# Where a norm's sum over partitions stands between two weight units of a two-layer decoder step

## The chip, the cores and the metric

The kernel runs on one core of one Trainium2 chip. The metric is the device time of one execution in microseconds (us), median of several runs.

## The reference

One inference step of a two-layer decoder on 256 prompt tokens and 32 sample tokens (8 requests of 4), width 1024. The part that the change touches is the feed-forward block, which stands at the start and the end of each layer:

```python
def rms_norm(x, g):
    xf = x.astype(jnp.float32)
    y = xf * lax.rsqrt(jnp.mean(xf * xf, axis=-1, keepdims=True) + EPS)
    return (y * g.astype(jnp.float32)).astype(x.dtype)
...
def swiglu_ffn(x, w_in, w_out):
    gate, up = jnp.split(x @ w_in, 2, axis=-1)
    return (jax.nn.silu(gate) * up) @ w_out
...
    x = x + 0.5 * swiglu_ffn(rms_norm(x, p['ln_ffn1']), p['w_ffn1_in'], p['w_ffn1_out'])
    y, new_pool, new_conv, k, v = mixer_groups(rms_norm(x, p['ln_mix']), pos0, pool_buf, conv_buf, past_k, past_v, p)
    x = x + y
    x = x + memory_attend(rms_norm(x, p['ln_cross']), mk, mv, p)
    x = x + 0.5 * swiglu_ffn(rms_norm(x, p['ln_ffn2']), p['w_ffn2_in'], p['w_ffn2_out'])
```

Everything is float32, with `D_MODEL` 1024 and `D_FF` 2816. The prompt and the sample tokens share the weights and go through the dense products together, as 288 columns.

## The kernel before

The program is written out by hand for each engine, with semaphores between them. Activations lie with the model dimension on the partitions: `x_residual` is 8 chunks of 128 rows by 288 tokens. A dense product streams weights in *units* of 128 x 2048 elements (1 MB), two buffers deep. For each unit, SyncE (SP) fetches the raw weights (it waits until VectorE is done with the unit two earlier), ScalarE rounds them in two halves to a short float format (`w_hi`, line 799), VectorE subtracts to get the rest (`w_lo`, line 1096), and TensorE does three matmuls for each of 8 chunks and two output columns (`w_hi` with `h_hi`, `w_hi` with `h_lo`, `w_lo` with `h_hi`, line 1620): 48 matmuls of 128 x 288 per unit. TensorE waits for each half of a unit's low part with `lo_ready`.

The tokens are rounded in the same way, into `h_hi` (ScalarE) and `h_lo` (VectorE), unnormalised but with the gain in. The norm's factor per token is applied behind the product: the squares of the 8 chunks are taken by ScalarE (`x_squares`, line 834), added up pairwise by VectorE (`squares_sum`, m = 1, 2, 3, line 1096), summed over the partitions by two matmuls with a matrix of ones (`norm`, TensorE, line 1620, into the tile `fixed`), then ScalarE takes the square root (line 839) and VectorE the reciprocal (line 1152) into `norm_r`.

There are four *dense stages* `f1in` and `f2in` in time order: the start and the end of layer 0, the start and the end of layer 1. Each has 22 units; a unit gives one gate chunk and one up chunk, in one of two accumulators (`pairs`, by turns). Per unit, VectorE scales both with `norm_r` (`gate_up <- pairs, norm_r`), which frees the accumulator, ScalarE takes the silu of the gate (line 850), VectorE multiplies and splits the product in `g_hi` and `g_lo`. The first two units (`pair_in(FIRST)`) are written ahead of a loop over the rest. I number the units 0, 1, 2, ... in a stage. In `pair_in`, ScalarE and VectorE each take the split of unit j+1 first, then the scaling and silu of unit j:

```python
                def pair_in(i):
                    for j in range(2):
                        split(L, i, u0 + j + 1)
                        if i is FIRST and j == 0:
                            norm_root(L, 3 * which)
                        dve.drain()
                        pair = acc(L, t0 + j, i)
```

so VectorE does unit 1's low part, then the norm's reciprocal, then the scaling of unit 0 and its product, then unit 2's low part; ScalarE rounds unit 2 only behind the silu of unit 0. Ahead of the stage stands `norm_in(L, n, 3)`: the low part of the last two token chunks and the last sum of squares. In the program's first stage these are written out apart, all sums behind the token chunks.

Of the kernel before, what the change touches and what calls it, by code (L numbers as in the profile page):

```python
# [94 lines left out]
UNITS, TURNS = {}, {}  # L95
# [14 lines left out]
FIRST = 0  # L110
# [46 lines left out]
def trunk_kernel(nc, a, o):  # L157

    with ExitStack() as ctx:
# [934 lines left out]
        def _(dve):  # L1094
# [6 lines left out]
            def split(L, i, u, halves=range(2)):  # L1101

                n = chunks_of(u) * 128
                for half in halves:
                    dve.wait_ge(hi_ready, half_value(L, i, u, half))
                    for s in parts(u, half, n):
                        last = tt(laid_out(w_lo, L, u, s), loaded(raw, L, u, s), laid_out(w_hi, L, u, s).bitcast(F32), ALU.subtract)
                    last.then_inc(lo_ready, 1)
# [19 lines left out]
            def norm_in(L, n, m):  # L1128

                rows_lo(L, n, m)  # L1130
                if m > 0:
                    squares_sum(L, n, m)

            def rows_lo(L, n, m):
# [14 lines left out]
            def norm_root(L, n):  # L1149

                dve.wait_ge(root_ready, L * 4 + n + 1)
                dve.reciprocal(norm_r[:, :], norm_r[:, :])  # L1152
                dve.drain()
# [18 lines left out]
            def ffn(L, which, fin, fout):  # L1172
                u0, t0 = UNITS[fin], TURNS[fin][0]

                def pair_in(i):
                    for j in range(2):
                        split(L, i, u0 + j + 1)
                        if i is FIRST and j == 0:
                            norm_root(L, 3 * which)
                        dve.drain()  # L1180
                        pair = acc(L, t0 + j, i)
                        scaled(gate_up[:, :, :], pair[:, :, 0:T]).then_inc(gate_scaled, 1)
                        free(dve.drain())
                        dve.wait_ge(silu_ready, L * (2 * KF) + i * 2 + (which * KF + j + 1))
                        tt(gate_up[:, 1, :], gate_up[:, 0, :], gate_up[:, 1, :], ALU.mult)
                        dve.drain()
                        m = i * 2 + j
                        hi, lo = (g[:, m, :] if i is FIRST else g[:, bass.ds(m, 1), :].rearrange("p o t -> p (o t)") for g in (g_hi, g_lo))
                        dve.tensor_copy(hi, gate_up[:, 1, :])
                        dve.drain()  # L1190
                        tt(lo, gate_up[:, 1, :], hi.bitcast(F32), ALU.subtract).then_inc(g_ready, 1)

                pair_in(FIRST)
                with dve.Fori(1, KF // 2) as i:
                    pair_in(i)
                after = (L, 1) if fout == "f1out" else (L + 1, 0)
                for m in range(4):
                    for n in range(3 * m + 1, 3 * m + 4):
                        if n < 12 or fout == "f1out":
                            split(L, 0, UNITS[fout] + n)  # L1200
                        elif L + 1 < DEPTH:
                            split(L + 1, 0, 0)
                        if m > 0 and n == 3 * m + 1:
                            if after[0] < DEPTH:
                                norm_in(*after, m - 1)
                            else:
                                final_rows(m - 1)
                        if L == 0 and fout == "f1out" and n == 2:
                            memory_scaled()
                        if L == 0 and fout == "f1out" and n == 5:  # L1210
                            memory_taken()
                    if m < 3 or after[0] < DEPTH:
                        residual(L, TURNS[fout][m], m, 0.5)
                if after[0] < DEPTH:
                    norm_in(*after, 3)
                else:
                    last_rows(L)
# [58 lines left out]
            for L in range(DEPTH):  # L1276
                if L == 0:
                    split(L, 0, 0, (1,))
                    for m in range(2, 4):
                        rows_lo(L, 0, m)  # L1280
                    for m in range(1, 4):
                        squares_sum(L, 0, m)
                ffn(L, 0, "f1in", "f1out")

# [9 lines left out]
                pair = acc(L, TURNS["state_in"][0])  # L1294
# [48 lines left out]
                pair = acc(L, TURNS["q"][0])  # L1343
# [4 lines left out]
                pair = acc(L, TURNS["k"][0])  # L1348
                scaled(z[:, QUADS + 2:QUADS + 4, :], M[:, 0:2, 0:T]).then_inc(keys_scaled, 1)
                free(scaled(z[:, QUADS:QUADS + 2, :], pair[:, :, 0:T]))  # L1350
                pair = win(6)
# [37 lines left out]
                for j in range(2):  # L1389
                    pair = acc(L, TURNS["att_s"][j])  # L1390
# [52 lines left out]
                pair = acc(L, TURNS["pool"][0])  # L1443
# [10 lines left out]
                pair = acc(L, TURNS["state_out"][0])  # L1454
# [4 lines left out]
                for j in range(2):  # L1459
                    pair = acc(L, TURNS["att_o"][j])  # L1460
# [4 lines left out]
                pair = acc(L, TURNS["pw"][0])  # L1465
# [22 lines left out]
                for n in range(4):  # L1488
# [8 lines left out]
                    pair = acc(L, TURNS["cq"][n])  # L1497
# [20 lines left out]
                for n in range(4):  # L1518
                    split(L, 0, UNITS["ckv"] + n + 1)
                    if n == 0:  # L1520
# [3 lines left out]
                        for j in range(2):  # L1524
                            dve.wait_ge(cq_spread, L * 2 + j + 1)
                            for e in range(2):
                                for d in range(2):
                                    k = 4 * j + 2 * e + d
# [5 lines left out]
                    for b in (2 * n, 2 * n + 1) if n > 0 else ():  # L1534
                        for half in range(2):
                            pair = acc(L, TURNS["mem_k"][2 * b + half])
# [25 lines left out]
                for j in range(2):  # L1562
                    pair = acc(L, TURNS["mkt"][j])
# [6 lines left out]
                for j in range(2):  # L1570
                    pair = acc(L, TURNS["cx_s"][j])
# [14 lines left out]
                for j in range(2):  # L1586
                    pair = acc(L, TURNS["cx_pt"][j])
# [30 lines left out]
        def _(pe):  # L1618
# [8 lines left out]
            def unit(L, i, u, pair, rhs, first=True, last=True, nk=8, k0=0, tokens=T, wait=None):  # L1627

                for k in range(nk):
                    if k % (nk // 2) == 0:  # L1630
                        pe.wait_ge(lo_ready, half_value(L, i, u, k // (nk // 2)) + 4)
                    if wait is not None:
                        wait(k0 + k)
                    r_hi, r_lo = rhs(k0 + k)
                    for m in range(2):
                        s = slice((2 * k + m) * P, (2 * k + m + 1) * P)
                        out = pair[:, m, 0:tokens]
                        mm(out, w_hi[:, slot(L, u), s], r_hi, first and k == 0, False)
                        mm(out, w_hi[:, slot(L, u), s], r_lo, False, False)
                        ins = mm(out, w_lo[:, slot(L, u), s], r_hi, False, last and k == nk - 1)  # L1640
                return ins.then_inc(acc_ready if last else unit_used, 1)

            def norm(L, n):

                pe.wait_ge(sq_summed, L * 4 + n + 1)
                for k in range(2):
                    ins = mm(M[:, STAT, 0:T], ones[:, :], x_squares[:, k, :], k == 0, k == 1)
                ins.then_inc(stat_ready, 1)
# [4 lines left out]
            def h_wait(L, n):  # L1653
                return lambda k: pe.wait_ge(h_ready, L * 32 + 8 * n + k + 1)

            def ffn(L, which, n, fin, fout):
                def pair_in(i):
                    for j in range(2):
                        pair = take(L, TURNS[fin][j], i)
                        unit(L, i, UNITS[fin] + j, pair, h, wait=h_wait(L, n))  # L1660
                        if i is FIRST and j == 0:
                            norm(L, n)

                pair_in(FIRST)
                with pe.Fori(1, KF // 2) as i:
                    pair_in(i)
                for m in range(4):
                    pair = take(L, TURNS[fout][m])
                    for q, nk in enumerate(OUT_PARTS):
                        if q == 2 and m == 3 and fout == "f2out" and L + 1 == DEPTH:  # L1670
                            last_unit(L, pair, nk, 8 * q)
                            continue
                        unit(L, 0, UNITS[fout] + 3 * m + q, pair, lambda k: (g_hi[:, k, :], g_lo[:, k, :]),
                                   q == 0, q == 2, nk, 8 * q,
                                   wait=(lambda k: pe.wait_ge(g_ready, L * (2 * KF) + which * KF + k + 1)) if m == 0 else None)
                        if q == 0 and m > 0 and fout == "f2out" and L + 1 == DEPTH:
                            final_turn(L, m - 1)
                        if q == 0 and m == 1 and fout == "f1out" and L == 0:
                            memory_turn()
# [56 lines left out]
            for at_n, n in enumerate(START_ORDER):  # L1736
# [10 lines left out]
                else:  # L1747
# [4 lines left out]
                    for e in range(2):  # L1752
                        k = 2 * n + e
# [5 lines left out]
            for L in range(DEPTH):  # L1759
                ffn(L, 0, 0, "f1in", "f1out")  # L1760

                pair = take(L, TURNS["state_in"][0])
# [60 lines left out]
                pair = take(L, TURNS["q"][0])  # L1823
# [3 lines left out]
                pair = take(L, TURNS["k"][0])  # L1827
# [104 lines left out]
                pair = take(L, TURNS["pool"][0])  # L1932
# [8 lines left out]
                pair = take(L, TURNS["state_out"][0])  # L1941
# [26 lines left out]
                for j in range(2):  # L1968
                    pair = take(L, TURNS["att_o"][j])
# [212 lines left out]
```

## Time and profile before

| what | value |
|---|---|
| median of 3 runs (lowest, highest) | 1436.9 us (1436.71, 1438.44) |
| the profiled execution, its own time | 1437.73 us |
| span of the profiled execution | 1436.0 us |
| TensorE matmuls, busy | 1413.5 us (98%) |
| VectorE, busy | 890.2 us (62%) |
| ScalarE, busy | 603.1 us (42%) |
| TensorE clock granted, of full speed | 1.00 in the whole span |
| DMA, mean rate over the span | 186 GB/s |

The span is the time from the first to the last instruction in the trace; the execution's own time is 1.7 us longer. Busy times of different engines overlap. A matmul's busy time is modelled and overlaps the next one's, so the distance between starts is the better measure of TensorE's pace.

### The profile page before, as it was taken

To read this page: it belongs to the slowest core of one execution; us is meant where nothing else is said; L and a number is where in the kernel's file an instruction comes from. 1 tells how busy PE (TensorE), PEld (TensorE's weight loads), DVE (VectorE), ACT (ScalarE), POOL (GpSimd) and SP (SyncE) were. 2 spreads that over 40 slices of the span, in tenths; PEclk is the share of its full clock that TensorE was granted. 3 is DMA by queue.
4 is the path that set the end of the run, shared out by engine and by line. 5 is a ranking of instruction groups with operands and counts; after the bars stand their busy time and mean duration, and the time that the engine had idled before them with its cause. 6 is when DMAs were issued, how large, how long until landed. Compare 5 with 4: busy or idle time off the path is not lost.

```text
span 1436.0 us, 28324 instructions
## 1 busy us (share of the span) xinstructions
PE 1413.5 (98%) x11162; PEld 1335.8 (93%) x11162; DVE 890.2 (62%) x1248; ACT 603.1 (42%) x861; POOL 119.4 (8%) x173
## 2 busy tenths in 40 slices
PE   7999999999999999999999999999999999999999
PEld 7999999979977899999999999998698779999998
DVE  6666656746656576665466664577466565766643
ACT  5333434444544353333343333343555424433332
POOL 0000500331011020000000000024100110000000
PEclk9999999999999999999999999999999999999999
DMA  6656745665476776565555655464665775555543
GB/s 182 176 162 184 260 156 179 177 221 196 149 269 229 263 194 172 157 175 162 168 165 154 173 170 167 162 182 155 218 204 194 265 267 195 153 159 162 168 162 114
DMA packets 301998, 266.39 MB, mean 186 GB/s; under 512 B 8278, under 2 KB 270232, under 8 KB 301882
## 3 DMA queue, kind: packets, MB, share of 16 engines
q1 hardware_dynamic: 287650, 217.95, 50.1%
q0 software_dynamic: 14096, 47.18, 9.4%
q8 instruction: 61, 1.00, 0.3%
q14 instruction: 23, 0.19, 0.0%
q10 hardware_dynamic: 168, 0.07, 0.0%
HBM read 254.88 MB, written 8.56 MB: 183 GB/s over the span
## 4 chain that ended last, share of the span: by engine, by line
PE 91%; DVE 3%; DMA 2%; ACT 1%; SPq 1%; issue 1%; DVEq 0%; ACTq 0%; POOLq 0%
PE pairs L1620 75%; PE fixed L1620 12%; PE pairs L1708 3%; DMA mem_v<-in_cache_mem_v 1%; SPq L526 1%; DMA att_kv<-in_cache_att_k 1%; DVE norm_r L1152 1%; PE fixed L1708 1%; SPq L518 0%; DVE w_lo L1096 0%; DMA param_rows<-in_ln_ffn 0%; DVE gate_up L1096 0%; DVE cq_rms L1523 0%; ACT h_hi L830 0%; ACT w_hi L799 0%
## 5 line engine op out<-in xcount | busy, mean ns | idle before, releaser
L1096 DVE TENSOR_TENSOR w_lo<-raw_weights,w_hi 128x1024 fp32r<-128x1024 f32 (+2 forms) x404 | 451.9, 1161 | 133.6 <-ACT w_hi L799 132.7
L1620 PE MATMUL pairs<-h_hi,w_hi 128*128 128x288 f32 x1760 | 520.5, 296 | 1.0 <-DVE w_lo L1096 0.7
L1620 PE MATMUL pairs<-h_lo,w_hi 128*128 128x288 f32 x1760 | 521.0, 296 | 0.0
L1620 PE MATMUL pairs<-h_hi,w_lo 128*128 128x288 f32 x1760 | 518.6, 295 | 0.0
L799 ACT ACTIVATE w_hi<-raw_weights 128x1024 fp32r<-128x1024 f32 (+2 forms) x404 | 383.3, 999 | 270.9 <-PE pairs L1620 221.6
L1620 PEld LDWEIGHTS pairs<-h_hi,w_hi 128*128 128x128 f32 x1760 | 331.2, 188 | 3.9 <-DVE w_lo L1096 1.9
L1620 PEld LDWEIGHTS pairs<-h_lo,w_hi 128*128 128x128 f32 x1760 | 331.0, 188 | 0.4
L1620 PEld LDWEIGHTS pairs<-h_hi,w_lo 128*128 128x128 f32 x1760 | 331.0, 188 | 0.0
L1620 PE MATMUL pairs<-g_lo,w_hi 128*128 128x288 f32 x704 | 208.4, 296 | 0.0
L1620 PE MATMUL pairs<-g_hi,w_lo 128*128 128x288 f32 x704 | 207.5, 295 | 0.0
L1620 PE MATMUL pairs<-g_hi,w_hi 128*128 128x288 f32 x704 | 206.9, 294 | 0.0
L850 ACT ACTIVATE gate_up<-gate_up 128x288 f32<-128x288 f32 x88 | 39.2, 445 | 329.4 <-DVE gate_up L1096 329.4
L1620 PEld LDWEIGHTS pairs<-g_hi,w_hi 128*128 128x128 f32 x704 | 132.5, 188 | 0.0
L1620 PEld LDWEIGHTS pairs<-g_lo,w_hi 128*128 128x128 f32 x704 | 132.3, 188 | 0.0
L1620 PEld LDWEIGHTS pairs<-g_hi,w_lo 128*128 128x128 f32 x704 | 132.3, 188 | 0.0
L1096 DVE TENSOR_TENSOR gate_up<-pairs,norm_r 128x576 f32<-128x576 f32 x88 | 66.7, 758 | 94.2 <-PE pairs L1620 93.0
L1620 PE MATMUL pairs<-y_hi,w_hi 128*128 128x288 f32 x256 | 76.3, 298 | 0.0
L1620 PE MATMUL pairs<-y_lo,w_hi 128*128 128x288 f32 x256 | 75.7, 296 | 0.0
L1620 PE MATMUL pairs<-y_hi,w_lo 128*128 128x288 f32 x256 | 75.3, 294 | 0.0
L1096 DVE TENSOR_TENSOR gate_up<-gate_up 128x288 f32<-128x288 f32 x88 | 40.4, 459 | 45.0 <-ACT gate_up L850 45.0
L571 POOL DMA_DIRECT2D conv_shifted<-conv_ext x32 | 16.9, 538 | 512.7 <-DVE conv_ext L1328 428.1
L1099 DVE SCALAR_TENSOR_TENSOR x_residual<-pairs,x_residual 128x576 f32<-128x576 f32 (+1 forms) x33 | 24.4, 739 | 48.5 <-PE pairs L1620 48.3
(300 smaller groups left out, 1494.4 us busy)
## 6 DMA issues: line engine op xcount, KB each, us to landing
raw_weights<-in_w_ffn_in SPq DMA_DIRECT2D x174, 512.0 KB
raw_weights<-in_w_ffn_out SPq DMA_DIRECT2D x32, 1024.0 KB
raw_weights<-in_w_in SPq DMA_DIRECT2D x18, 1024.0 KB
mem_kv<-in_cache_mem_k POOLq DMA_DIRECT2D x16, 1024.0 KB, 5.4
raw_weights<-in_w_ckv SPq DMA_DIRECT2D x16, 1024.0 KB
raw_weights<-in_w_ffn_out SPq DMA_DIRECT2D x16, 768.0 KB
raw_weights<-in_w_out SPq DMA_DIRECT2D x8, 1024.0 KB
raw_weights<-in_w_cq SPq DMA_DIRECT2D x8, 1024.0 KB
```

The costliest lines, as they stand in the source:

```text
L526: eng.dma_start(tile[:, c, :], cache[L, bass.ds(which, 1), :, :, :].rearrange("o p h d -> p (o h d)")).then_inc(kv_sem(False, n), 16)
L571: eng.dma_start(dst, cxt[k * LANES:(k + 1) * LANES, :, s:s + n]).then_inc(shifted_landed, 16)
L799: return act.activation(out, in_, ACT.Copy)
L850: act.activation(gate_up[:, 0, :], gate_up[:, 0, :], ACT.Silu).then_inc(silu_ready, 1)
L1096: return dve.tensor_tensor(out, in0, in1, op)
L1099: return dve.scalar_tensor_tensor(out, in0, scalar, in1, op0, op1)
L1152: dve.reciprocal(norm_r[:, :], norm_r[:, :])
L1620: return pe.matmul(out, lhsT, rhs, start=start, stop=stop, **kw)
L1708: return pe.transpose(out, in_, ident[0:n, 0:n])
```

## The change

On TensorE, `norm` is taken inside unit 1 of each dense stage's first pair, ahead of the unit's fourth chunk, and no longer between unit 0 and unit 1. On VectorE, the last sum of squares of a dense stage's norm leaves `norm_in` (and the written-out start) and stands between the two halves of unit 1's low part. The norms of the mixer and the cross attention keep their place.

```diff
--- before.py
+++ after.py
@@ -1128,7 +1128,7 @@
             def norm_in(L, n, m):
 
                 rows_lo(L, n, m)
-                if m > 0:
+                if 0 < m < 3 or (m == 3 and n in (1, 2)):
                     squares_sum(L, n, m)
 
             def rows_lo(L, n, m):
@@ -1174,9 +1174,13 @@
 
                 def pair_in(i):
                     for j in range(2):
-                        split(L, i, u0 + j + 1)
                         if i is FIRST and j == 0:
+                            split(L, i, u0 + 1, (0,))
+                            squares_sum(L, 3 * which, 3)
+                            split(L, i, u0 + 1, (1,))
                             norm_root(L, 3 * which)
+                        else:
+                            split(L, i, u0 + j + 1)
                         dve.drain()
                         pair = acc(L, t0 + j, i)
                         scaled(gate_up[:, :, :], pair[:, :, 0:T]).then_inc(gate_scaled, 1)
@@ -1278,7 +1282,7 @@
                     split(L, 0, 0, (1,))
                     for m in range(2, 4):
                         rows_lo(L, 0, m)
-                    for m in range(1, 4):
+                    for m in range(1, 3):
                         squares_sum(L, 0, m)
                 ffn(L, 0, "f1in", "f1out")
 
@@ -1657,9 +1661,13 @@
                 def pair_in(i):
                     for j in range(2):
                         pair = take(L, TURNS[fin][j], i)
-                        unit(L, i, UNITS[fin] + j, pair, h, wait=h_wait(L, n))
-                        if i is FIRST and j == 0:
-                            norm(L, n)
+                        def rows_ready_then_norm(k, j=j):
+
+                            h_wait(L, n)(k)
+                            if j == 1 and k == 3:
+                                norm(L, n)
+
+                        unit(L, i, UNITS[fin] + j, pair, h, wait=rows_ready_then_norm if i is FIRST else h_wait(L, n))
 
                 pair_in(FIRST)
                 with pe.Fori(1, KF // 2) as i:
```

The order of instructions on TensorE at the border of unit 0 and unit 1, first dense stage (`h_` and `w_` are the halves of tokens and weights, `fixed` the norm's sum), before:

```order
L1620 MATMUL pairs<-h_lo,w_hi 128x288
L1620 MATMUL pairs<-h_hi,w_lo 128x288
L1620 MATMUL fixed<-x_squares,ones 128x288 [waits sq_summed]
L1620 MATMUL fixed<-x_squares,ones 128x288
L1620 MATMUL pairs<-h_hi,w_hi 128x288 [waits h_ready,lo_ready,acc_free]
L1620 MATMUL pairs<-h_lo,w_hi 128x288
```

and after the change:

```order
L1624 MATMUL pairs<-h_lo,w_hi 128x288
L1624 MATMUL pairs<-h_hi,w_lo 128x288
L1624 MATMUL pairs<-h_hi,w_hi 128x288 [waits h_ready,lo_ready,acc_free]
L1624 MATMUL pairs<-h_lo,w_hi 128x288
L1624 MATMUL pairs<-h_hi,w_lo 128x288
```

The norm's two matmuls are gone from the border: unit 1 begins right behind unit 0. They stand again inside unit 1, behind 18 of its matmuls, of which the last three are shown:

```order
L1624 MATMUL pairs<-h_hi,w_hi 128x288
L1624 MATMUL pairs<-h_lo,w_hi 128x288
L1624 MATMUL pairs<-h_hi,w_lo 128x288
L1624 MATMUL fixed<-x_squares,ones 128x288 [waits sq_summed,h_ready]
L1624 MATMUL fixed<-x_squares,ones 128x288
L1624 MATMUL pairs<-h_hi,w_hi 128x288
L1624 MATMUL pairs<-h_lo,w_hi 128x288
```

The wait for the last sum of squares (`sq_summed`) now stands in the middle of a unit. The next place is VectorE at the start of the third dense stage, between the last token chunks (`h_lo`) and the scaling of unit 0; before:

```order
L1099 SCALAR_TENSOR_TENSOR h_lo<-x_residual,params_all,h_hi 128x288 [waits x_rounded] x2
L1096 TENSOR_TENSOR x_squares<-x_squares 128x576 [waits sq_ready]
L1096 TENSOR_TENSOR w_lo<-raw_weights,w_hi 128x1024 [waits hi_ready] x2
L1152 RECIPROCAL norm_r<-norm_r 128x288 [waits root_ready]
L1096 TENSOR_TENSOR gate_up<-pairs,norm_r 128x576 [waits acc_ready]
```

and after:

```order
L1099 SCALAR_TENSOR_TENSOR h_lo<-x_residual,params_all,h_hi 128x288 [waits x_rounded] x2
L1096 TENSOR_TENSOR w_lo<-raw_weights,w_hi 128x1024 [waits hi_ready]
L1096 TENSOR_TENSOR x_squares<-x_squares 128x576 [waits sq_ready]
L1096 TENSOR_TENSOR w_lo<-raw_weights,w_hi 128x1024 [waits hi_ready]
L1152 RECIPROCAL norm_r<-norm_r 128x288 [waits root_ready]
L1096 TENSOR_TENSOR gate_up<-pairs,norm_r 128x576 [waits acc_ready]
```

The last sum moved from ahead of unit 1's low part to between its two halves. The same at the first dense stage, where all three sums stand behind the token chunks; before:

```order
L1099 SCALAR_TENSOR_TENSOR h_lo<-x_residual,params_all,h_hi 128x288 [waits x_rounded] x4
L1096 TENSOR_TENSOR x_squares<-x_squares 128x576 [waits sq_ready] x3
L1096 TENSOR_TENSOR w_lo<-raw_weights,w_hi 128x1024 [waits hi_ready] x2
L1152 RECIPROCAL norm_r<-norm_r 128x288 [waits root_ready]
L1096 TENSOR_TENSOR gate_up<-pairs,norm_r 128x576 [waits acc_ready]
```

and after:

```order
L1099 SCALAR_TENSOR_TENSOR h_lo<-x_residual,params_all,h_hi 128x288 [waits x_rounded] x4
L1096 TENSOR_TENSOR x_squares<-x_squares 128x576 [waits sq_ready] x2
L1096 TENSOR_TENSOR w_lo<-raw_weights,w_hi 128x1024 [waits hi_ready]
L1096 TENSOR_TENSOR x_squares<-x_squares 128x576 [waits sq_ready]
L1096 TENSOR_TENSOR w_lo<-raw_weights,w_hi 128x1024 [waits hi_ready]
L1152 RECIPROCAL norm_r<-norm_r 128x288 [waits root_ready]
L1096 TENSOR_TENSOR gate_up<-pairs,norm_r 128x576 [waits acc_ready]
```

Here the third sum alone has moved. Nothing moves on ScalarE or in the DMA queues.

## Rows read from the trace of the kernel before

**Rows 1.** The page's chain that ended last, by engine.
```profile
PE 91%; DVE 3%; DMA 2%; ACT 1%; SPq 1%; issue 1%; DVEq 0%; ACTq 0%; POOLq 0%
```

**Rows 2.** That chain in order of time: start us, us, what.
```profile
519.66 0.98 PE fixed L1620 x4
...
527.18 203.38 PE pairs L1620 x1536
730.56 0.98 PE fixed L1620 x4
...
738.02 197.02 PE pairs L1620 x1488
```

**Rows 3.** Timeline, TensorE, third dense stage: start us, us, engine and line, instruction.
```profile
730.39 1.13 PE L1620 MATMUL fixed<-x_squares,ones 128*128 128x288 f32 x4
...
737.58 0.29 PE L1620 MATMUL pairs<-h_hi,w_lo 128*128 128x288 f32 x1
738.02 0.41 PE L1620 MATMUL pairs<-h_hi,w_hi 128*128 128x288 f32 x1
```

**Rows 4.** Timeline, VectorE, third dense stage; idle time ahead and its releaser in brackets.
```profile
726.60 0.76 DVE L1096 TENSOR_TENSOR x_squares<-x_squares 128x576 f32<-128x576 f32 x1
727.54 2.36 DVE L1096 TENSOR_TENSOR w_lo<-raw_weights,w_hi 128x1024 fp32r<-128x1024 f32 x2 [0.19 <-ACT w_hi L799]
732.10 1.95 DVE L1152 RECIPROCAL norm_r<-norm_r 128x288 f32<-128x288 f32 x1 [2.19 <-ACT norm_r L839]
734.18 0.76 DVE L1096 TENSOR_TENSOR gate_up<-pairs,norm_r 128x576 f32<-128x576 f32 x1
...
736.74 2.36 DVE L1096 TENSOR_TENSOR w_lo<-raw_weights,w_hi 128x1024 fp32r<-128x1024 f32 x2
...
741.76 2.35 DVE L1096 TENSOR_TENSOR w_lo<-raw_weights,w_hi 128x1024 fp32r<-128x1024 f32 x2
```

**Rows 5.** Timeline, ScalarE, third dense stage.
```profile
731.57 0.50 ACT L839 ACTIVATE norm_r<-fixed,small 128x288 f32<-128x288 f32 x1 [1.81 <-PE fixed L1620]
...
734.97 0.45 ACT L850 ACTIVATE gate_up<-gate_up 128x288 f32<-128x288 f32 x1 [1.60 <-DVE gate_up L1096]
735.32 1.99 ACT L799 ACTIVATE w_hi<-raw_weights 128x1024 fp32r<-128x1024 f32 x2
```

**Rows 6.** TensorE's waits, whole program: us in total, times, longest us.
```profile
PE pairs L1708 <- DMA att_kv<-in_cache_att_k: 3.0, 4, 1.3
...
PE pairs L1620 <- DVE w_lo L1096: 0.7, 2, 0.5
```

**Rows 7.** Timeline, TensorE, first dense stage.
```profile
20.32 1.24 PE L1620 MATMUL fixed<-x_squares,ones 128*128 128x288 f32 x4 [0.32 <-DVE x_squares L1096]
21.50 0.37 PE L1620 MATMUL pairs<-h_hi,w_hi 128*128 128x288 f32 x1
...
28.62 0.40 PE L1620 MATMUL pairs<-h_hi,w_hi 128*128 128x288 f32 x1 [0.51 <-DVE w_lo L1096]
```

**Rows 8.** Timeline, VectorE and ScalarE, first dense stage.
```profile
17.84 2.42 DVE L1096 TENSOR_TENSOR x_squares<-x_squares 128x576 f32<-128x576 f32 x3
...
18.86 1.99 ACT L799 ACTIVATE w_hi<-raw_weights 128x1024 fp32r<-128x1024 f32 x2
...
20.18 2.35 DVE L1096 TENSOR_TENSOR w_lo<-raw_weights,w_hi 128x1024 fp32r<-128x1024 f32 x2
...
20.87 1.28 ACT L839 ACT_TABLE_LOAD   x1
...
22.16 0.50 ACT L839 ACTIVATE norm_r<-fixed,small 128x288 f32<-128x288 f32 x1
```

**Rows 9.** Timeline, TensorE, program's start.
```profile
7.93 0.41 PE L1708 MATMUL fixed<-shape_consts,param_rows 40*128 40x40 f32 x2 [7.93 <-DMA param_rows<-in_ln_ffn]
...
13.64 0.44 PE L1620 MATMUL pairs<-h_hi,w_hi 128*128 128x288 f32 x1
13.88 0.34 PE L1620 MATMUL pairs<-h_lo,w_hi 128*128 128x288 f32 x1
```

## Prediction

> **What bounds the kernel now.** I read the chain of work that ended last first. TensorE holds 91% of it, VectorE 3% [rows 1]: the time is TensorE's instruction stream, plus the few places where it waits for another engine. So the question is only whether the change makes TensorE wait more or less.
>
> Next the same chain in order of time, at the dense stages' starts. Of the four, three (the second half of layer 0 and both of layer 1) show one picture [rows 2]: the norm's two ones-matmuls begin at 519.66 in the second stage and 730.56 in the third, and the next place where TensorE's stream is broken, the first matmul of unit 2, comes at 527.18 and 738.02, that is 7.52 and 7.46 us later. The fourth stage repeats the third, so the pattern stands three times. Between them lie the norm itself (0.98 us) and unit 1 (48 matmuls). The long piece behind the break gives the pace: 203.38 us for 1536 matmuls, 0.1324 us each, so 48 take 6.36 and the norm with unit 1 takes 7.34. TensorE is thus only 0.1 to 0.2 us behind at the break by these rows, and 0.31 us by its own timeline: the last matmul of unit 1 starts at 737.58 and the next would at 737.71, but starts at 738.02 [rows 2, 3].
>
> What it waits for is in VectorE's and ScalarE's timelines of that stage [rows 4, 5]. The norm starts at 730.39 (the chain counts from the end of the piece ahead, 730.56) [rows 3]. Then, one after the other: square root at 731.57, reciprocal at 732.10 (1.95 us), scaling at 734.18 (0.76), silu at 734.97 (0.45), rounding of unit 2's weights at 735.32, their low part at 736.74 (a pair of halves in 2.36, so the first half is done at 737.92), and the first matmul of unit 2 at 738.02. None of these has slack: ScalarE's program puts unit 2's rounding behind the silu of unit 0, VectorE's puts unit 2's low part behind the product with that silu. The chain from norm to unit 2 is 7.63 us, TensorE's own work over the same stretch about 7.3. The list of TensorE's waits says the same in small: for the weights' low part only 0.7 us over the whole program [rows 6].
>
> The wait that the change could take away would be TensorE waiting for the last sum of squares. In that stage this sum runs from 726.60 to 727.36 [rows 4], 3 us before the norm needs it. Only the first stage shows such a wait, 0.32 us ahead of the norm at 20.32 [rows 7].
>
> **The change, part by part.**
>
> *The norm's matmuls move behind 18 matmuls of unit 1.* They are the same two instructions on the same operands, so TensorE's own work is unchanged (0.98 us, taken inside a unit instead of between two). But everything behind the sum starts 18 × 0.1324 = 2.38 us later [rows 2], and the chain has no slack to give, so the first matmul of unit 2 is 2.38 us later while TensorE has reached it at the old time. In the third stage: 740.40 instead of 738.02, and TensorE waits 2.7 us there instead of 0.3. Three such stages: 7.14 us. What is late next: unit 3. Its low part starts a fixed 5 us behind unit 2's, and TensorE needs it 6.36 us behind unit 2's first matmul, so the delay is paid once per stage and neither grows nor shrinks. Behind that, every transfer TensorE later waits for (cached pages, memory values) is issued after weights were used or after scores and values were done, so it moves along and absorbs nothing.
>
> *The last sum moves between the two low-part halves of unit 1.* In the third stage VectorE's first half starts at 727.54, after an idle 0.19 us in which it waited for ScalarE's rounding [rows 4], so taking the 0.76 us sum out from ahead of it does not bring the half forward; the second and fourth go the same way. Sum and second half then end about 0.76 us later, at 730.66 instead of 729.90. TensorE wants the second half only at its 25th matmul of unit 1, after 733; the sum, done at 729.5, is wanted at about 732.8. Both are hidden. What queues behind them on VectorE is the reciprocal, which now waits for the later root anyway: its idle time ahead goes from 2.19 to about 3.8 us. SP waits for the second half before it issues unit 3's weights, so these are requested 0.76 us later, and wanted 2.38 us later: no cost. If that cover failed, the price would be 0.76 us a stage.
>
> *The first stage.* Here the new order does bring something. Three sums run from 17.84, and the low part of unit 1 starts behind them at 20.18; its first half is ready at about 21.36 and unit 1 starts at 21.50 [rows 7, 8]. With one sum fewer ahead, VectorE is free at about 19.5, ScalarE's first half (begun at 18.86, two in 1.99) is there at about 19.9, the low part at about 21.1, and unit 1 starts at about 21.2: 0.3 us earlier, and without the norm ahead of it. But the norm comes 18 matmuls later, at 21.2 + 2.38 + 0.1 = 23.7. From norm to square root is 1.18 us in the third stage (730.39 to 731.57), which makes 24.9 against 22.16 before, where a table load that began at 20.87 and took 1.28 held it [rows 8]. So the chain is 2.7 us late, and unit 2's first matmul, at 28.62 before [rows 7], comes at 31.3. Bounds: 2.4, if the first half comes no earlier but the table load's hold is all given back, to 3.0, if it comes 0.3 us later than I think.
>
> **The sum.** 3 × 2.38 + 2.7 = 9.8 us. The bounds per stage are 2.1 (the switch to the norm's matmuls costs 0.3 us less inside a unit than between two) and 2.7 (0.3 more), the first stage 2.4 to 3.0: together 8.7 to 11.1. The profiled execution took 1437.73, of which the span is 1436.0; it becomes 1447.5, the span 1445.8. The median shown is 1436.9, 0.8 below the profiled one, so I forecast 1446.7.
>
> **The rivals.**
>
> *Not slower: the break at unit 2 is not set by the norm.* If unit 2's weights were held by something with slack of its own (their transfer, or the release of unit 0's buffer), the norm could move 2.38 us for nothing, and the 0.32 us of the first stage would be gained: about 1436.5. The point from which this decides is 2.38 us of slack in the chain. Against it: silu, rounding and low part follow one another with gaps under 0.6 us, and TensorE waits at this break already [rows 2, 4, 5]. I give it 3 in 100.
>
> *Partly absorbed.* The chain gets shorter, as ScalarE and VectorE are idle longer ahead of it, or later stalls shrink by a part. The links are fixed durations, so at most the hand-overs could; half the sum gives about 1442. 5 in 100.
>
> *The clock falls in the new waits.* Nothing in the middle of this trace waits as long as 2.7 us on TensorE for its next matmul; the longest listed wait is 1.3 us [rows 6]. After the long idle time at the program's start matmuls still come 0.24 us apart at 13.64 and 13.88 [rows 9], against 0.1324 later: the first is what the 1.2 GHz level gives, the second the 2.4 one, although the profile's strip of granted clock shows full speed throughout. That slow stretch runs from 7.93 to 13.88, 6.0 us. If each of the four new waits brought as much, it would cost 6.0 × (1 − 0.1324 / 0.24) = 2.7 us a stage, 10.8 in all, so 1457.5 as an upper end; half of that is likelier if it happens, 1452. The Trainium skill (TensorE: Matmul & The Clock Gate, section "HAM oscillation — how this bites in real kernels") warns of just this: waits between bursts of matmuls can put the clock back to the half rate, and the next burst starts slow. By that rule the sum would be this rival's; no row of the trace of before shows it, since the 1536 matmuls behind the short wait at 527.18 keep their 0.1324 us [rows 2]. I give it 10 in 100.
>
> **How the numbers follow.** The forecast, slower by the delayed chain alone, has 82 in 100, with 1445 to 1449 as its own range (the bounds of the sum and the spread of the three runs). To hold the time 8 times in 10 the range takes in a part of the neighbours: 1443.5 to 1450.5. A difference within 0.2% (2.9 us) is about what the measurement can't tell from none; faster by more than that would need a gain that no row offers, 0.01. Same takes the first rival and a little of the second, 0.04; slower the rest, 0.95.
>
> **What would show it.** Right: four waits of TensorE for the weights' low part of about 2.7 us (3 in the first stage), each just ahead of unit 2; reciprocal and square root about 2.4 us later against unit 1's first matmul; 7.5 us from norm to unit 2 as before; the rest of the stages as long as before. Wrong: unit 2 less than 7 us behind the norm (the chain had slack), the waits there but the end not later (something downstream absorbed them), or matmuls 0.24 us apart behind the waits (the clock). If TensorE waits inside unit 1 ahead of the norm or of the second half, the new order on VectorE costs what I hid.

## The result, and the profile after

The changed kernel takes 1451.97 us (median of 4, 1451.48 to 1452.3), the kernel before 1437.12 (median of 4, with one more run beside it): slower by a ratio of 1.0101, 95% interval 1.0089 to 1.0113. The span of the profiled execution is 1450.1 us against 1436.0, which is 14.1 us more, and its mean granted clock 0.996 against 1.00. I had forecast 1446.7, with 1450.5 as the upper end.

TensorE's waits over the whole program (us in total, times, longest), which answer to [rows 6]:

```profile
PE pairs L1624 <- DVE w_lo L1096: 10.1, 4, 2.5
...
PE pairs L1716 <- DMA att_kv<-in_cache_att_k: 2.1, 2, 1.1
```

Four waits for the weights' low part, 10.1 us together, stand where two of 0.7 us stood. The chain that ended last, in order of time, shows where in the third stage one of them comes from (start us, us, what), as [rows 2] did for the kernel before:

```profile
738.89 0.98 PE fixed L1624 x4
...
739.90 0.51 ACT norm_r L839
...
740.43 1.95 DVE norm_r L1152
...
742.51 0.77 DVE gate_up L1096
...
743.31 0.45 ACT gate_up L850
...
745.16 1.15 DVE w_lo L1096
...
746.35 3.72 PE pairs L1624 x26
```

From the norm at 738.89 to the first matmul of unit 2 at 746.35 are 7.46 us, to the hundredth what [rows 2] show. The links are the old ones in the old time; only the norm's start has moved against TensorE's units. VectorE's timeline in that stage answers to [rows 4]:

```profile
733.49 1.23 DVE L1096 TENSOR_TENSOR w_lo<-raw_weights,w_hi 128x1024 fp32r<-128x1024 f32 x1 [1.00 <-ACT w_hi L799]
734.63 0.75 DVE L1096 TENSOR_TENSOR x_squares<-x_squares 128x576 f32<-128x576 f32 x1
735.30 1.22 DVE L1096 TENSOR_TENSOR w_lo<-raw_weights,w_hi 128x1024 fp32r<-128x1024 f32 x1
740.43 1.95 DVE L1152 RECIPROCAL norm_r<-norm_r 128x288 f32<-128x288 f32 x1 [3.92 <-ACT norm_r L839]
```

The first half of unit 1's low part is followed by the last sum and the second half, and then VectorE is idle for 3.92 us ahead of the reciprocal, where it was 2.19.

The new thing is in TensorE's timeline of the first stage. Each row is one matmul, with the wait ahead of it in brackets:

```profile
27.82 0.29 PE L1624 MATMUL pairs<-h_hi,w_lo 128*128 128x288 f32 x1
30.62 0.40 PE L1624 MATMUL pairs<-h_hi,w_hi 128*128 128x288 f32 x1 [2.51 <-DVE w_lo L1096]
30.86 0.29 PE L1624 MATMUL pairs<-h_lo,w_hi 128*128 128x288 f32 x1
30.99 0.30 PE L1624 MATMUL pairs<-h_hi,w_lo 128*128 128x288 f32 x1
31.12 0.32 PE L1624 MATMUL pairs<-h_hi,w_hi 128*128 128x288 f32 x1
31.25 0.43 PE L1624 MATMUL pairs<-h_lo,w_hi 128*128 128x288 f32 x1
31.48 0.44 PE L1624 MATMUL pairs<-h_hi,w_lo 128*128 128x288 f32 x1
...
34.60 0.34 PE L1624 MATMUL pairs<-h_hi,w_hi 128*128 128x288 f32 x1
34.78 0.29 PE L1624 MATMUL pairs<-h_lo,w_hi 128*128 128x288 f32 x1
```

Unit 2 begins at 30.62 behind a wait of 2.51 us. The step to its second matmul is 0.24 us, as it was in the kernel before behind a wait of 0.51 (28.62 to 28.85), where the clock was full: this one step is no sign of the clock. The next matmuls come 0.13 us apart, from 31.25 on they come 0.24 apart, and from about 34.60 on 0.13 again: 14 or 15 matmuls at half the pace. The busy time of each engine in stretches, with the granted clock in the column PEclk, says why; the first three stretches are in stage one, the others behind unit 2's first matmul in stages two, three and four:

```profile
core 0: us, PE busy (x) PEld busy (x) DVE busy (x) ACT busy (x) POOL busy (x), PEclk, DMA share, GB/s
...
30.60:31.20 0.60, 0.58 (x4) 0.58 (x5) 0.60 (x1) 0.00 (x0) 0.00 (x0) 1.00 0.00 0
31.20:34.60 3.40, 3.40 (x16) 3.40 (x15) 2.65 (x6) 2.02 (x3) 0.00 (x0) 0.51 0.42 115
34.60:36.00 1.40, 1.40 (x12) 1.40 (x12) 1.40 (x2) 0.33 (x1) 0.00 (x0) 0.97 1.16 331
...
533.00:536.40 3.40, 3.40 (x17) 3.40 (x16) 2.74 (x5) 2.35 (x3) 0.00 (x0) 0.50 0.68 196
...
746.30:750.00 3.70, 3.65 (x27) 3.65 (x28) 2.95 (x5) 1.68 (x3) 0.00 (x0) 1.00 0.27 73
...
1246.40:1249.80 3.40, 3.40 (x16) 3.40 (x16) 2.74 (x6) 2.34 (x3) 0.00 (x0) 0.50 0.67 197
```

Behind the wait the granted clock was 0.51 from 31.20 to 34.60, which is the 1.2 GHz level, and 1.00 and 0.97 around it. The second stage shows the same (0.50) and so does the fourth (0.50); the third keeps 1.00. TensorE had been idle for 2.5 us just ahead, in all four.

Where the 14.1 us arise can be read from VectorE's timelines of both kernels. The table gives the start of the last residual addition ahead of a stage, of the scaling of unit 0 (which hangs on the norm) and of the scaling of unit 4 (behind the slow matmuls), each after minus before:

| stage | ahead of it | scaling of unit 0 | scaling of unit 4 |
|---|---|---|---|
| 1 | -0.73 (first weight matmul 12.04, 12.77) | +2.00 (26.78, 24.78) | +3.47 (51.50, 48.03) |
| 2 | +2.02 (515.38, 513.36) | +4.45 (527.74, 523.29) | +5.94 (552.46, 546.52) |
| 3 | +5.94 (730.17, 724.23) | +8.33 (742.51, 734.18) | +8.40 (765.78, 757.38) |
| 4 | +9.62 (1228.78, 1219.16) | +11.98 (1241.09, 1229.11) | +13.55 (1265.86, 1252.31) |

The first stage has no residual addition ahead of it; its row counts from the first weight matmul, and ScalarE's rounding of unit 1 is moved by as much (18.86 before [rows 8]). The lines for it, the first of the kernel before, the others of the changed one:

```profile
12.77 0.59 PE L1620 MATMUL pairs<-h_hi,w_hi 128*128 128x288 f32 x1
...
12.04 0.59 PE L1624 MATMUL pairs<-h_hi,w_hi 128*128 128x288 f32 x1
...
18.14 1.99 ACT L799 ACTIVATE w_hi<-raw_weights 128x1024 fp32r<-128x1024 f32 x2
...
20.55 0.37 PE L1624 MATMUL pairs<-h_hi,w_hi 128*128 128x288 f32 x1 [0.94 <-issue]
```

From the first column to the second is the delayed chain: 2.73 + 2.43 + 2.39 + 2.36 = 9.9 us. From the second to the third is the slow pace: 1.47 + 1.49 + 0.07 + 1.57 = 4.6 us, nearly nothing in the one stage that kept its clock. What is left, from a stage's third column to the next one's first, with the start and the end, is -0.73 - 1.45 + 0.00 + 1.22 + 0.55 = -0.4 us. These parts cancel and are not small each. Of the 1.45 that come back between the first stage and the second, 1.1 lie in TensorE's waits for cached pages (2.0 us there before, 0.9 after) and 0.45 in the pace of the loop (last section).

### The profile page after: what moved, and what is told of

Its sections match the earlier page's. It is cut to its first block, busy times and chain, and to the rows that moved or that the text cites. A ratio compares the mean times of both kernels' runs of the same rounds, so it can differ in the third digit from the quotient of the medians.

```text
span 1450.1 us, 28328 instructions
## 1 busy us (share of the span) xinstructions
PE 1419.0 (98%) x11162; PEld 1341.6 (93%) x11162; DVE 889.9 (61%) x1248; ACT 603.4 (42%) x861; POOL 119.7 (8%) x173
## 4 chain that ended last, share of the span: by engine, by line
PE 93%; DVE 3%; DMA 2%; ACT 1%; SPq 1%; issue 1%; DVEq 0%; ACTq 0%; POOLq 0%
PE pairs L1624 76%; PE fixed L1624 12%; PE pairs L1716 3%; DMA mem_v<-in_cache_mem_v 1%; PE fixed L1716 1%; DMA att_kv<-in_cache_att_k 1%; DVE norm_r L1152 1%; DVE w_lo L1096 0%; DVE gate_up L1096 0%; SPq L518 0%; DMA param_rows<-in_ln_ffn 0%; SPq L526 0%; DVE cq_rms L1527 0%; ACT L990 0%; DVEq L1452 0%
## 5 line engine op out<-in xcount | busy, mean ns | idle before, releaser
L1624 PE MATMUL pairs<-h_hi,w_hi 128*128 128x288 f32 x1760 | 523.6, 297 | 11.1 <-DVE w_lo L1096 10.1
```

The lines of the kernel that those rows point to most:

```text
L1624: return pe.matmul(out, lhsT, rhs, start=start, stop=stop, **kw)
```

## The experiments

**Theory 1** is that the loss is a delayed chain of 9.9 us and 4.6 us of lower clock behind the waits that it makes. (The expectations below put the chain at about 9.6; the table above gives 9.9.) The **rivals**: that VectorE's new order carries a part of it, that a norm inside a unit costs by itself, and that the 4.6 us are transfers or the loop's pace and not the clock. The kernels of a batch ran with the kernel before beside them, which took 1437.33 us (median of 15) in the first batch and 1436.86 (median of 23 with those) in the second.

| kernel | median us | ratio to before, 95% interval | longest wait ahead of unit 2 | stages at the low clock in the profile |
|---|---|---|---|---|
| the changed kernel | 1451.97 | 1.0101 (1.0089 to 1.0113) | 2.5 us | 3 of 4 |
| VectorE's part alone | 1438.15 | 1.0005 (0.9996 to 1.0014) | none listed | 0 |
| TensorE's part alone | 1450.35 | 1.0092 (1.0076 to 1.0107) | 2.5 us | 2 |
| changed, wait filled | 1448.16 | 1.0079 (1.0065 to 1.0092) | none listed | 0 |
| before, chain lengthened | 1450.54 | 1.0082 (1.0063 to 1.0101) | 2.5 us | 4 |
| norm behind 6 matmuls | 1440.22 | 1.0020 (1.0011 to 1.0029) | 0.9 us | 0 |
| norm behind 12 matmuls | 1443.16 | 1.0048 (1.0035 to 1.0061) | 1.7 us | 0 |
| norm earlier than before | 1436.21 | 0.9992 (0.9983 to 1.0001) | 0.5 us | 0 |

**VectorE's part alone.** The changed kernel with the norm back at the border of unit 0 and unit 1:

```diff
-                        def rows_ready_then_norm(k, j=j):
...
-                        unit(L, i, UNITS[fin] + j, pair, h, wait=rows_ready_then_norm if i is FIRST else h_wait(L, n))
+                        unit(L, i, UNITS[fin] + j, pair, h, wait=h_wait(L, n))
+                        if i is FIRST and j == 0:
+                            norm(L, n)
```

> The change's VectorE part alone: the last sum between the halves of unit 1's low part, the norm back between unit 0 and unit 1. Theory 1 (the norm's later place delays the chain, and the long wait behind it lowers the clock): nothing in three stages, since the sum is done at about 729.5 and the norm wants it at 730.4; in the first stage the norm waits for the sum about 0.5 us longer. So 1437 to 1438, no matmul at the slow pace. Rival (the new order on VectorE, with weights asked for 0.76 us later, is part of the loss): 1438.5 to 1441.

Measured: no change that the interval tells from none, 0.8 us more at the median (0.6 less to 2.0 more by the interval). TensorE's only wait for the last sum is in the first stage, twice as long as I thought:

```profile
PE fixed L1624 <- DVE x_squares L1096: 1.1, 1, 1.1
```

It is not free there. The norm stands ahead of unit 1 and now waits for a sum that is done only at 21.13, while the first half of unit 1's low part is done at 20.46:

```profile
18.16 1.99 ACT L799 ACTIVATE w_hi<-raw_weights 128x1024 fp32r<-128x1024 f32 x2
...
19.23 1.23 DVE L1096 TENSOR_TENSOR w_lo<-raw_weights,w_hi 128x1024 fp32r<-128x1024 f32 x1 [0.51 <-ACT w_hi L799]
20.38 0.75 DVE L1096 TENSOR_TENSOR x_squares<-x_squares 128x576 f32<-128x576 f32 x1
...
25.07 0.76 DVE L1096 TENSOR_TENSOR gate_up<-pairs,norm_r 128x576 f32<-128x576 f32 x1
```

Counted from ScalarE's rounding of unit 1 (18.16 here, 18.86 before), the scaling of unit 0 is 0.99 us later than before (25.07, 24.78) and that of unit 4 still 0.94 (48.27, 48.03). In the other three stages the scaling of unit 0 is within 0.02 us of before, counted from the last residual addition. So the order alone costs about 0.9 us in one stage, too little for the interval. In the changed kernel, where the norm no longer stands ahead of unit 1, the same order lets unit 1 begin 0.23 us sooner, so the rival that VectorE's order carries a part of the loss falls.

**TensorE's part alone.** The kernel before with the norm ahead of unit 1's fourth chunk; the last sum stays ahead of unit 1's low part:

```diff
-                        unit(L, i, UNITS[fin] + j, pair, h, wait=h_wait(L, n))
-                        if i is FIRST and j == 0:
-                            norm(L, n)
+                        def rows_ready_then_norm(k, j=j):
...
+                        unit(L, i, UNITS[fin] + j, pair, h, wait=rows_ready_then_norm if i is FIRST else h_wait(L, n))
```

> The change's TensorE part alone: the norm ahead of unit 1's fourth chunk, VectorE's order as before. Theory 1: all of the loss, plus about 0.3 us because unit 1 of the first stage starts later: 1451.5 to 1453, with waits of 2.5 us ahead of unit 2 in all four stages and 14 or 15 matmuls 0.24 us apart behind three or four of them. Rival (the VectorE order carries part of it): below 1450.

Measured: 13.0 us over the kernel before beside it, 1.15 below the lower end I gave and near the rival's bound, but with the same waits as the full change:

```profile
PE pairs L1620 <- DVE w_lo L1096: 10.1, 4, 2.5
```

But here the granted clock behind them fell in two stages only, the first and the fourth (the stretches begin where unit 2 begins or up to 0.3 us ahead of it):

```profile
31.00:35.40 4.40, 4.16 (x20) 4.16 (x21) 3.65 (x7) 2.19 (x3) 0.00 (x0) 0.63 0.35 100
...
532.00:536.00 4.00, 3.76 (x28) 3.76 (x29) 3.25 (x7) 1.79 (x3) 0.00 (x0) 1.00 0.79 258
...
746.00:750.00 4.00, 3.70 (x28) 3.70 (x29) 3.25 (x6) 1.74 (x3) 0.00 (x0) 1.00 0.28 71
...
1244.00:1247.30 3.30, 3.28 (x14) 3.29 (x15) 2.62 (x4) 1.32 (x3) 0.00 (x0) 0.51 0.16 46
```

So the low clock is not the same in every execution with the same wait. Of the four executions timed, three have a mean granted clock of 0.998 (1448.64 to 1450.44 us) and one 0.995 (1452.71): the slower time goes with the lower clock, and the 1.6 us to the full change are about what one stage's slow matmuls cost. In the first stage the chain is 2.97 us late, counted from the rounding of unit 1 (18.52 to the scaling at 27.41, where it was 18.86 to 24.78), 0.2 more than in the full change, as expected.

**The wait filled.** The changed kernel with 19 matmuls that compute nothing the output uses, between unit 1 and unit 2 of each stage's first pair:

```diff
+                        if i is FIRST and j == 1:
+                            for _ in range(19):
+                                mm(M[:, NEWS, 0:T], h_hi[:, 0, 0:P], h_hi[:, 0, :])
```

> The changed kernel, with 19 more matmuls of 128x288 behind unit 1 of each stage's first pair, into a bank that nothing reads, 19 x 0.132 = 2.5 us: they fill the wait and do not move the chain. Theory 1 (about 9.6 us of delayed chain, 4.5 us of lower clock): the wait falls under 0.5 us, no matmul behind it is at the slow pace, and the time is 1446 to 1448. Rival (the 4.5 us beyond the chain come from something else, a slower pace of the loop or transfers): stays at 1451 to 1453.

Measured: 3.8 us under the changed kernel though TensorE does 76 matmuls more, 10.8 us over the kernel before (9.3 to 13.2 by the interval, which takes in the chain's 9.9), just above the 1446 to 1448 I gave. The third stage, as an example, with the 19 matmuls in one row:

```profile
740.87 2.66 PE L1624 MATMUL fixed<-h_hi 128*128 128x288 f32 x19
743.55 0.40 PE L1624 MATMUL pairs<-h_hi,w_hi 128*128 128x288 f32 x1
743.79 0.29 PE L1624 MATMUL pairs<-h_lo,w_hi 128*128 128x288 f32 x1
743.92 0.30 PE L1624 MATMUL pairs<-h_hi,w_lo 128*128 128x288 f32 x1
```

The filling ends just before unit 2 may begin, at 743.55, and its matmuls go on 0.13 us apart. In the profiled execution the granted clock behind it stays at 1.00 in all four stages; two of them:

```profile
30.60:34.00 3.40, 3.39 (x26) 3.32 (x26) 2.69 (x5) 1.35 (x3) 0.00 (x0) 1.00 0.15 41
...
743.50:747.00 3.50, 3.47 (x27) 3.45 (x27) 2.75 (x5) 1.48 (x3) 0.00 (x0) 1.00 0.20 57
```

This takes the clock's part from the chain's: the chain is as late as ever, and the slow matmuls are gone. That they came from transfers or from the loop falls.

**The chain lengthened, the norm not moved.** The kernel before with one more reciprocal into scratch on VectorE:

```diff
                             norm_root(L, 3 * which)
+                            dve.reciprocal(gate_up[:, 0, :], norm_r[:, :])
```

> The kernel before, with one more reciprocal of 128x288 into scratch between the norm's reciprocal and the scaling of unit 0, in each of the four stages: 2.0 us more in the chain, the norm's place and the order of the sums untouched. Theory 1: the wait ahead of unit 2 grows to about 2.3 us whatever lengthens the chain: 4 x 2.0 = 8 us of chain, and the clock falls behind some of the waits, 0 to 6 us: 1445 to 1451. Rival (the loss is tied to the norm's matmuls inside a unit): 1437 to 1439.

Measured: 13.2 us over the kernel before at the median, with executions from 1446.5 (mean clock 0.998) over 1448.68 (0.996) to 1452.4 and 1452.93 (0.995). In the profiled one, the slowest, the waits are these:

```profile
PE pairs L1621 <- DVE w_lo L1096: 8.9, 4, 2.5
```

and all four stages fall to the low level, 0.57 or 0.58 in the 4 us behind unit 2's first matmul; the first and the third of them:

```profile
31.00:35.00 4.00, 4.00 (x19) 4.00 (x19) 3.25 (x6) 2.06 (x3) 0.00 (x0) 0.57 0.32 92
...
748.00:752.00 4.00, 3.80 (x17) 3.80 (x18) 3.25 (x7) 1.84 (x3) 0.00 (x0) 0.57 0.27 77
```

A late reciprocal does all that the moved norm does. That a norm inside a unit costs by itself falls.

**The norm behind 6 and behind 12 matmuls.** The changed kernel with the norm at unit 1's second or third chunk:

```diff
-                            if j == 1 and k == 3:
+                            if j == 1 and k == 1:
```

> The changed kernel with the norm ahead of unit 1's second chunk: behind 6 of its matmuls instead of 18. Theory 1: chain 6 x 0.1324 = 0.79 us later in three stages and about 1.1 in the first, 3.5 us in all; a wait of about 1.1 us ahead of unit 2, like waits in the kernel before that keep the pace, so no slow matmuls: 3 to 4.5 us over the kernel before run beside it. Rival (the norm inside a unit costs by itself, not by its lateness): nearly all of the loss stays, 9 us or more.

> The changed kernel with the norm behind 12 matmuls of unit 1. Theory 1: chain 1.59 us later in three stages and about 1.9 in the first, 6.7 us in all, wait ahead of unit 2 about 1.9 us. If the clock falls behind such a wait as it does behind 2.3 to 2.5 us, 1.5 us more in each stage it meets: up to 12.7 us over the kernel before. If the clock keeps its pace: 6 to 7.5 us. Which of the two is open.

Measured: 3.4 and 6.3 us over the kernel before, where the chain alone gives 3.5 and 6.7. TensorE's waits behind 6 matmuls:

```profile
PE pairs L1624 <- DVE w_lo L1096: 4.5, 5, 0.9
```

and behind 12:

```profile
PE pairs L1624 <- DVE w_lo L1096: 6.9, 4, 1.7
```

In the profiled execution with 12 the clock stays at 1.00 behind all four waits, as here in the first and third stage:

```profile
30.20:34.00 3.80, 3.80 (x29) 3.80 (x29) 3.05 (x6) 1.84 (x3) 0.00 (x0) 1.00 0.30 84
...
741.00:745.00 4.00, 3.90 (x29) 3.91 (x30) 3.25 (x7) 1.94 (x3) 0.00 (x0) 1.00 0.31 88
```

Of its six executions four have a mean clock of 1.00 and take 1442.55 to 1443.20 us; the other two have 0.998 and 0.996 and take 1444.68 and 1448.29. These means suggest that the low clock comes behind waits of 1.7 us too, only less often; where in those two executions it fell was not traced. With 6 matmuls nine of ten executions have 1.00 and one 0.999.

**The norm earlier.** The kernel before with the norm ahead of unit 0's last chunk in stages two to four:

```diff
+                            if j == 0 and k == 7 and not first_stage:
+                                norm(L, n)
```

> The kernel before with the norm moved the other way: ahead of unit 0's last chunk (6 matmuls earlier) in the second, third and fourth stages, where the last sum is done 3 us before; the first stage as before. Theory 1: the chain ends 0.79 us earlier, and TensorE's wait of about 0.3 us ahead of unit 2 vanishes in those three stages: 0.9 us faster, at most the edge of what can be measured. Rival (the place of the norm only matters when late, and the 0.3 us is not the chain's): no wait goes away.

Measured: 0.65 us faster at the median, with an interval that takes in no change. TensorE's waits for low part:

```profile
PE pairs L1620 <- DVE w_lo L1096: 1.3, 2, 0.8
```

In the third and fourth stages the wait ahead of unit 2 is gone, as I thought. In the second it is gone too, but TensorE waits 0.8 us ahead of unit 3, whose weights land late; ScalarE's rounding of that unit shows it:

```profile
529.92 2.00 ACT L799 ACTIVATE w_hi<-raw_weights 128x1024 fp32r<-128x1024 f32 x2 [3.05 <-DMA raw_weights<-in_w_ffn_in]
```

This rounding waited for the same transfer before too, for 1.28 us; why it lands later here is open. Counted from the last residual addition, the scaling of unit 4 is 0.43 and 0.34 us sooner than before in the third and fourth stages and 0.68 later in the second. So the one version that goes the other way is no worse than the kernel before and not clearly better.

## Why the prediction was wrong

*The bound and the chain: right.* In the third stage the chain from norm to unit 2 is 7.46 us before and after, and its delay is 2.43, 2.39 and 2.36 us in the three stages where I had 18 matmuls at 0.1324, 2.38. Six, twelve and (filled) eighteen matmuls cost 3.4, 6.3 and 10.8 us, close to the straight line that a chain without slack gives (by the traces of these three 3.6, 6.7 and 9.9).

*The first stage: right.* I had 2.7 us, it was 2.73 against the start of that execution, and 2.73 in the filled kernel too, counted from the rounding of unit 1 (18.20 to 26.85, where it was 18.86 to 24.78). Unit 1 begins 2.41 us behind that rounding (20.55 less 18.14) where it was 2.64 before (21.50 less 18.86): 0.23 sooner, and I had 0.3. So the four delays add up to 9.9, and I had 9.8.

*VectorE's part: right for this change.* It costs nothing in three stages and brings 0.2 us in the first; alone, with the norm ahead of unit 1, it would cost about 0.9 there. The idle time ahead of the reciprocal is 3.92 us, I had 3.8. *No absorption downstream: right in the sum,* -0.4 us between the stages, but as parts that cancel. The waits for cached pages are shorter by 0.9 us in the whole program (3.0 before, 2.1 after); in the other traces they add up to 0.9 to 3.8 us, so whether the change has a hand in it is not shown.

*The step that failed is the clock.* I priced it as a rival of 10 in 100 and ended the range at 1450.5, so the sum went without it: nothing was added for the pace behind the four new waits. It happened in three stages of four and cost 4.6 us; with the chain's 9.9, and the 0.4 that came back between the stages, that is the 14.1 by which the span grew. The measured time is close to the 1452 that I gave for the rival's likelier half, but in part by luck: that was 1.35 us in each of four stages, and it was about 1.5 in three. My argument against it was that no row of the trace of before shows it, since the matmuls behind a short wait at 527.18 keep their pace. That was true and proved nothing: the wait there was 0.2 us, the longest listed one 1.3, and the new ones are 2.5. The trace had no wait of the length that I was forecasting, so the row that bore on it was the only other long idle time, the program's start [rows 9], and that one spoke for the rival. The warning of the Trainium skill (TensorE: Matmul & The Clock Gate, section "HAM oscillation — how this bites in real kernels") that waits between bursts of matmuls can put the clock back was the better guide; this case's rows agree, with a granted clock of 0.51 from 31.20 to 34.60. The kernel that the Trainium skill shows there has longer waits than these, and its next burst starts slow; here 2.5 us were enough, and the burst starts at the full clock (1.00 from 30.60 to 31.20) and falls behind that.

*What stays open:* which of several equal waits brings the low clock. The third stage keeps its clock in the changed kernel and falls in the one with the longer chain; two, three and four stages of four fell in profiled executions with waits between 2.1 and 2.5 us.

## What to carry to other kernels

An instruction that moves later into a stretch where its own engine is busy looks free there, and need not be: the price is its delay less the slack of the chain behind it, and a chain that ends in a wait of a few tenths of a microsecond has none. When a change makes a new wait on TensorE that is longer than any in the trace, price the clock behind it as a term of the sum and not as an outside chance: here 2.5 us of wait cost up to 1.6 us more. If such a wait can't be removed, matmuls that compute nothing can hold the clock: they gave back 3.8 of the 14.8 us.

## What was not expected of the hardware

The clock's fall comes with a delay: in the first stage the granted clock is still 1.00 behind the wait, and the slow matmuls begin 0.63 us behind unit 2's first (31.25 less 30.62), in the second 1.44 us (533.01 less 531.57) and in the fourth 1.42 (1246.35 less 1244.93). And it is a matter of chance for the same program: executions of the kernel with the longer chain span 6.4 us, in step with their mean clock.

The steady pace of a stage's loop takes one of two values. From unit 4's scaling to unit 21's the first stage needs 6.373 us per unit before (48.03 to 156.38) and 6.347 after (51.50 to 159.40), and the third 6.347 before (757.38 to 865.27) and 6.373 after (765.78 to 874.12). That moves a stage by 0.45 us either way; why is open.
